# Expert feed-forward in rounds of token-count order, with 64-slot tiles as fp32 products on two column groups

## The edit

The experts are sorted by their number of tokens (`rank`), and work comes in 8 rounds, one for each expert in that order (`ROUNDS`, first the rank, then its tiles). The three largest have two tiles each, the five others one. Each round fetches its 33 pairs once, and splits them once for both tiles: 264 pairs in place of 363. So there are 11 tiles as before, of which 9 are `FULL`, the old form. Two are `HALF`: the third expert's second tile and the whole of the smallest expert. A HALF tile has 64 slots. Its products are fp32, straight from the fetched slot with no split; each has a stationary operand of 64 slots and 256 moving columns, and the two products of a 512-column block write partitions 0 to 63 and 64 to 127 (column groups 0 and 1) of the same 256 columns of a bank. Only in unit 5 (`q` = 5) is it one product with 128 stationary columns. Its inputs are `XEB` = `XEH` + `XEL`, its hidden values `HB` are copied unrounded.

The order of the rounds is ranks 0, 1, 2, 7, 3, 4, 5, 6. Gathers are always for two tiles but the last, hosted by rounds 0, 1, 2, 4 and 6; in rounds with two tiles they sit at pairs 23 to 26, two at a time. All expert fetches now take their address from registers and begin only after `rank`; SP reads eight numbers for it. The constants `LAST` (1 MB) are fetched just ahead of round 4's first pair. The w2 part does all of its first 512 output columns, then the second 512. In the first dispatch the gather and `spread` are for two tiles, and DVE splits no weights ahead of them (`pairs_to(2)` goes). ACT has the same loop as the one of PE below, with `pairs_to`, SiLU, the roundings and the copies of gathers at the same values of `r`; on DVE `pick` is at `r` = 5, the weighted copy of the first half at `r` = 27, `XEB` at 28 and `spread_kept` at 29. The core of the diff:

```diff
-OVERFLOW = 3
-SLOT_TILES = EXPERTS + OVERFLOW
+FULL, HALF = "full", "half"
+ROUNDS = ((0, (FULL, FULL)), (1, (FULL, FULL)), (2, (FULL, HALF)), (7, (HALF,)), (3, (FULL,)), (4, (FULL,)), (5, (FULL,)), (6, (FULL,)))
+TILES = [(k, rank, 1 if kind is HALF else n, kind) for k, (rank, kinds) in enumerate(ROUNDS) for n, kind in enumerate(kinds)]
+HOSTED = {0: 1, 1: 2, 2: 3, 4: 4, 6: 5}
+H = P // 2
...
-GATHERS = ((0, 1), (1, 1), (2, 2), (4, 2), (6, 2), (8, 2), (10, 1))
+GATHERS = ((0, 2), (2, 2), (4, 2), (6, 2), (8, 2), (10, 1))
...
+        def unit_bank(q, side):
+
+            return bank[2 * (q % 2) + side]
+
+        def down_bank(half, side):
+
+            return bank[2 * half + side]
...
+        def turned_bank(k, q, side):
+
+            return bank[2 * (q % 2) + (1 - side if alone(k) else side)]
...
+                    left = p - PAIR_SLOTS
+                    if FULL in kinds_of(left):
+                        sp.wait_ge(pair_taken, split_pair(left) + 1)
+                    if HALF in kinds_of(left):
+                        half_left(left)
...
+                if p == 0:
+
+                    sp.wait_ge(ranked, 1)
+                    which = [nc.values_load(idx8[0:1, 0, j:j + 1], engines=[mybir.EngineType.SP], min_val=0,
+                                            max_val=EXPERTS - 1,
+                                            skip_runtime_bounds_check_because="an index of one of the eight experts")
+                             for j in range(EXPERTS)]
...
+                if k == 4 and r == 0:
+                    sp.dma_start(LAST[:, :, :], final_rows).then_inc(last_in, 16)
+                sp.dma_start(pair(p), experts[bass.ds(which[ROUNDS[k][0]] * TILE_PAIRS + r, 1)]).then_inc(pair_loaded[p % PAIR_SLOTS], 16)
...
+                for t in range(2):
+                    ins = pe.matmul(bank[6][:, 0:EXPERTS], ONES[:, :], MASK[:, t, :], start=t == 0, stop=t == 1)
+                ins.then_inc(count_mm, 1)
+                pe.wait_ge(ranks_ready, 1)
+                pe.matmul(bank[6][:, 0:16], BEFORE[:, :], MASK[:, :, :].rearrange("p a b -> p (a b)"), start=True, stop=True)
+                pe.matmul(bank[6][:, 16:24], ONES[:, :], MASK[:, 0, :], start=True, stop=True).then_inc(place_mm, 1)
...
+            def unit_pair(k, p, q, kks, i, side, kind):
+
+                o, w = unit_bank(q, side), 2 * unit_width(q)
+                for kk in kks:
+                    at = kk * w % 1024
+                    if kind is FULL:
+                        ins = passes(p, at, w, o[:, 0:w], XEH[:, kk, i % 2, :], XEL[:, kk, i % 2, :], kk == 0, kk == KD - 1,
+                                     side == 0 and kk == kks[0])
+                    elif q < UNITS - 1:
+                        columns = pair(p)[:, at:at + 512].rearrange("p (a b c) -> p a b c", a=2, b=2)
+                        for g in range(2):
+                            ins = pe.matmul(o[g * H:(g + 1) * H, 0:T].rearrange("p (a c) -> p a c", a=2),
+                                            XEB[:, kk, g * H:(g + 1) * H], columns[:, :, g, :], start=kk == 0, stop=kk == KD - 1)
                     else:
+                        ins = pe.matmul(o[:, 0:T], XEB[:, kk, :], pair(p)[:, at:at + T], start=kk == 0, stop=kk == KD - 1)
+                    if kk == KD - 1:
+                        ins.then_inc(e_unit, 1)
+                if kind is HALF and kks[-1] < KD - 1:
+                    ins.then_inc(pair_read, 1)
...
+            def down_pair(k, p, blocks, i, side, kind):
+
+                for b in blocks:
+                    half, f = divmod(b, FH)
+                    o, at = down_bank(half, side), b % 2 * 512
+                    if kind is FULL:
+                        ins = passes(p, at, 512, o[:, :], HEH[:, side, f, :], HEL[:, side, f, :], f == 0, f == FH - 1,
+                                     side == 0 and b == blocks[0])
+                    else:
+                        for g in range(2):
+                            ins = pe.matmul(o[g * H:(g + 1) * H, 0:T], HB[:, f, :], pair(p)[:, at + g * T:at + (g + 1) * T],
+                                            start=f == 0, stop=f == FH - 1)
+                    if f == FH - 1:
+                        ins.then_inc(e_down, 1)
...
+                    elif r < 22 and r == 4 * q:
+
+                        if alone(k):
+                            pe.wait_ge(e_hidden, units_to(k, q - 2))
+                        else:
+                            pe.wait_ge(e_hl, units_to(k, q - 2))
+                    elif r >= 22:
+                        for b in (2 * r - 44, 2 * r - 43):
+                            if b == 0 and alone(k):
+                                pe.wait_ge(e_hidden, units_to(k, UNITS - 2))
+                            if b == 0 and not alone(k):
+                                pe.wait_ge(e_hl, units_to(k, UNITS - 2))
+                            if b < FH and b % 2 == 0:
+                                pe.wait_ge(e_hl, units_to(k, b // 2))
+                            if b == FH and hosted and not alone(k):
+
+                                pe.wait_ge(e_xe, moved_units(hosted + 1))
+                    if FULL in ROUNDS[k][1]:
+                        pe.wait_ge(pair_taken, split_pair(p) + 1)
+                    else:
+                        pe.wait_ge(pair_loaded[p % PAIR_SLOTS], 16 * (p // PAIR_SLOTS + 1))
+                    for i, side, kind in sides(k):
+                        if r < 22:
+                            per = 2 if q < UNITS - 1 else 4
+                            unit_pair(k, p, q, range((r - 4 * q) * per, (r - 4 * q + 1) * per), i, side, kind)
+                        else:
+                            down_pair(k, p, (2 * r - 44, 2 * r - 43), i, side, kind)
+                    if r == 3 and k:
+                        back_to_tokens(k - 1)
+                    if r in TURNED_AT:
+                        hidden_turned(k, TURNED_AT[r])
+                    if r == last_turn(k):
+                        hidden_turned(k, UNITS - 1)
+                    for n in gathers_at(k, r):
+                        gather(hosted, n)
+                    if r == 29 and k + 1 < len(ROUNDS):
+                        for i, _, _ in sides(k + 1):
+                            spread(i)
...
+                for n in range(8):
                     gather(0, n)
                 own_sums()
-                for i in range(SLOT_TILES):
-                    expert_tile(i)
-                back_to_tokens(SLOT_TILES - 1)
+                spread(0)
+                spread(1)
+                for k in range(len(ROUNDS)):
+                    expert_round(k)
+                back_to_tokens(len(ROUNDS) - 1)
...
+            def rank():
+
+                dve.wait_ge(count_mm, 1)
+                link(V.scalar_tensor_tensor(COUNT[:, :], bank[6][:, 0:EXPERTS], 8.0, cn("iota8"), ALU.mult, ALU.subtract))
+                link(V.max(RANKED[:, :], COUNT[:, :]))
+                link(V.max_index(idx8[:, 0, :], RANKED[:, :], COUNT[:, :]))
+                V.tensor_copy(IDXS[:, :], idx8[:, 0, :]).then_inc(ranked, 1)
+                dve.wait_ge(ranked, 1)
+                for t in range(2):
+                    ins = V.tensor_scalar(OH[:, t, :], IDXS[:, :], IDXF[:, 2 * t + 1:2 * t + 2], None, ALU.is_equal)
+                link(ins)
+                for t in range(2):
+                    ins = V.scalar_tensor_tensor(MASK[:, t, :], IDXS[:, :], IDXF[:, 2 * t:2 * t + 1], OH[:, t, :],
+                                                 ALU.is_equal, ALU.add)
+                ins.then_inc(ranks_ready, 1)
...
-                pairs_to(2)
+                tokens_low(0)
+                rank()
+                tokens_low(1)
                 dve.wait_ge(place_mm, 1)
-                r = bank[6]
-                V.tensor_copy(KEPT[:, :], r[:, 0:32]).then_inc(place_kept, 1)
+                V.tensor_copy(KEPT[:, 0:24], bank[6][:, 0:24]).then_inc(place_kept, 1)
                 dve.wait_ge(place_kept, 1)
                 V.scalar_tensor_tensor(PLACE[:, 0, :], KEPT[:, 0:8], 1.0, MASK[:, 0, :], ALU.add, ALU.mult)
                 link(V.scalar_tensor_tensor(PLACE[:, 1, :], KEPT[:, 8:16], 1.0, KEPT[:, 16:24], ALU.add, ALU.add))
                 link(V.tensor_tensor(PLACE[:, 1, :], PLACE[:, 1, :], MASK[:, 1, :], ALU.mult))
+                link(V.tensor_scalar(PLACE_MORE[:, :, :], PLACE[:, :, 0:3], -float(P), None, ALU.add))
                 pick(0)
-                for n in range(4):
-                    dve.wait_ge(xt_hi, n + 1)
-                    at = slice(n % 2 * 512, (n % 2 + 1) * 512)
-                    V.tensor_tensor(XTL[:, n // 2, at], bank[2 + n][:, :], XTH[:, n // 2, at].bitcast(F32),
-                                    ALU.subtract).then_inc(xt_lo, 1)
-                for n in range(2, 4):
+                pick(1)
+                tokens_low(2)
+                tokens_low(3)
...
+                spread_kept(0)
+                spread_kept(1)
...
+UNIT_AT = {3: 0, 7: 1, 11: 2, 15: 3, 19: 4, 21: 5}
```

(50 more changed lines are left out.)

480 lines of the change are left out of this document (258 added, 222 removed).

## The program it belongs to

```python
def swiglu_2(x, w1, w3, w2):
    return (jax.nn.silu(x @ w1) * (x @ w3)) @ w2

def moe_ffn(x, router_w, router_b, w1, w3, w2):
    logits = (x @ router_w).astype(jnp.float32) + router_b
    top_val, top_idx = lax.top_k(logits, TOP_K)
    weights = jax.nn.softmax(top_val, axis=-1)
    combine = jnp.sum(jax.nn.one_hot(top_idx, N_EXPERTS, dtype=jnp.float32) * weights[..., None], axis=-2)
    y = jnp.zeros_like(x)
    for e in range(N_EXPERTS):
        y = y + combine[..., e:e + 1].astype(x.dtype) * swiglu_2(x, w1[e], w3[e], w2[e])
    return y
```

## The kernel as it stood

| | us |
|---|---|
| median of 3 runs | 2577.34 (2576.32 to 2584.93) |
| the profiled execution, its own time | 2573.42 |
| its span | 2571.6 |
| PE busy | 2439.5 |
| DVE busy | 1690.1 |
| ACT busy | 1220.2 |
| mean granted clock of TensorE | 0.979 |
| first gather of the dispatch starts | 1982.47 |
| first product of the experts starts | 1992.88 |
| last product of the experts has ended | 2558.12 |

### Its profile

The page is one execution under the profiler, slowest core; times in us unless marked ns, Lnnn a source line. Parts: engine busy times, 40 slices in busy tenths (PEclk is TensorE's granted clock), DMA queues, the critical chain, the costliest instruction groups (busy, mean ns, idle before and its releaser), DMA issues.

```text
span 2571.6 us, 39507 instructions
## 1 busy us (share of the span) xinstructions
PE 2439.5 (95%) x14867; PEld 2048.0 (80%) x14867; DVE 1690.1 (66%) x3482; ACT 1220.2 (47%) x2118; POOL 0.2 (0%) x4
## 2 busy tenths in 40 slices
PE   7998899999888899999998999999998999999998
PEld 3853678888674899997897999987887788888886
DVE  3567553333567766656756666656857889889888
ACT  3236343223336655442303645542214688888876
POOL 0000000000000000000000000000000000000000
PEclk8999999999999999999999999999998999999999
DMA  8348423323224565543324565533324899999995
GB/s 321 98 142 288 139 83 98 102 92 98 69 95 164 177 197 186 176 135 95 103 73 137 169 194 180 163 95 96 95 75 155 288 328 358 333 331 351 350 342 212
DMA packets 196749, 461.99 MB, mean 180 GB/s; under 512 B 21840, under 2 KB 22096, under 8 KB 196048
## 3 DMA queue, kind: packets, MB, share of 16 engines
q1 hardware_dynamic: 196560, 459.47, 53.2%
HBM read 458.33 MB, written 1.05 MB: 179 GB/s over the span
## 4 chain that ended last, share of the span: by engine, by line
PE 88%; DVE 7%; DMA 1%; ACT 1%; issue 1%; SPq 0%; DVEq 0%; ACTq 0%
PE bank L778 11%; PE bank L777 11%; PE bank L774 11%; PE bank L999 8%; PE bank L1019 6%; PE bank L1022 6%; PE bank L1023 6%; PE bank L736 6%; PE bank L794 3%; PE bank L797 3%; PE bank L798 3%; PE bank L926 2%; PE bank L974 2%; PE bank L863 1%; DMA ring<-stream 1%
## 5 line engine op out<-in xcount | busy, mean ns | idle before, releaser
L2098 DVE TENSOR_TENSOR WL<-ring,WH 128x512 fp32r<-128x512 f32 x632 | 411.7, 687 | 247.3 <-ACT WH L1492 246.0
L1492 ACT ACTIVATE WH<-ring 128x512 fp32r<-128x512 f32 x632 | 375.1, 625 | 297.2 <-PE bank L774 204.7
L2155 DVE TENSOR_TENSOR WLE<-slots,WHE 128x1024 fp32r<-128x1024 f32 x363 | 439.0, 1222 | 65.9 <-ACT WHE L1492 58.5
L1492 ACT ACTIVATE WHE<-slots 128x1024 fp32r<-128x1024 f32 x363 | 382.8, 1060 | 80.3 <-PE bank L1019 79.8
L778 PE MATMUL bank<-AH,WL 128*128 128x256 f32 (+1 forms) x864 | 272.5, 315 | 0.0
L774 PE MATMUL bank<-AH,WH 128*128 128x256 f32 (+1 forms) x864 | 270.8, 313 | 1.3 <-DVE WL L2098 1.3
L777 PE MATMUL bank<-AL,WH 128*128 128x256 f32 (+1 forms) x864 | 271.9, 315 | 0.0
L999 PE MATMUL bank<-X,ring 128*128 128x256 f32 x1024 | 249.4, 391 | 5.4 <-ACT A L1492 5.4
L999 PEld LDWEIGHTS bank<-X,ring 128*128 128x128 f32 x1024 | 190.5, 193 | 41.1 <-issue 7.8
L1019 PE MATMUL bank<-WHE,XEH 128*128 128x512 f32 (+1 forms) x528 | 201.7, 382 | 4.0 <-DVE WLE L2155 2.5
L1023 PE MATMUL bank<-WLE,XEH 128*128 128x512 f32 (+1 forms) x528 | 197.1, 373 | 0.0
(11 more groups left out here) (333 smaller groups left out, 4824.5 us busy)
## 6 DMA issues: line engine op xcount, KB each, us to landing
ring<-stream SPq DMA_DIRECT2D x992, 256.0 KB, 2.7
slots<-experts SPq DMA_DIRECT2D x363, 512.0 KB, 5.3
con<-consts SPq DMA_DIRECT2D x1, 3204.0 KB, 12.8
X<-xin SPq DMA_DIRECT2D x1, 2048.0 KB, 10.3
par<-params SPq DMA_DIRECT2D x1, 1302.5 KB, 5.7
LAST<-final_rows SPq DMA_DIRECT2D x1, 1024.0 KB, 7.9
out<-ZO SPq DMA_DIRECT2D x4, 256.0 KB, 2.0
con<-consts SPq DMA_DIRECT2D x1, 132.0 KB, 2.9
```

The lines of the kernel that those rows point to most:

```text
L1492: return nc.scalar.activation(o, i, fn, **kw)
L2098: V.tensor_tensor(WL[:, s % SPLIT, :], ring[:, c % RING, :], WH[:, s % SPLIT, :].bitcast(F32), ALU.subtract).then_inc(w_taken, 1)
L2155: V.tensor_tensor(WLE[:, p % PAIR_SPLIT, :], pair(p), WHE[:, p % PAIR_SPLIT, :].bitcast(F32), ALU.subtract).then_inc(pair_taken, 1)
```

## On the chip

New time over old: 0.9962, so close to no change.

The changed kernel takes 2571.09 us (median of 11 runs, 2563.51 to 2575.34), the kernel before 2577.34 over 11 runs. The ratio is 0.9962, with a 95% interval of 0.9948 to 0.9977, which is 9.8 us less (5.9 to 13.4); the two medians alone lie 6.3 apart, inside that interval. The forecast was 2564.8, 12.5 us less. The prediction drew the line for faster at 2569.6, 7.7 us under the kernel before. The median is just over that line and the ratio's 9.8 is past it, so the measurement does not settle on which side of it the change falls.

What follows compares the result with a forecast made beforehand. PE, busy 95%, was taken as the bound. First product at 1999.0, 531.7 us of rounds and 14.9 of waits end at 2545.6, 12.5 us less; median forecast 2564.8, range 2550 to 2580 us.

Steps and rivals of the forecast that it cites:

- The bound: Experts' stage: PE never stops, so 99 fetches and 99 splits less are worth nothing.
- A HALF tile: Two HALF tiles: column groups run side by side, 0.455 us a block, saving 13.5 us each, together 27.
- Going in and out of column groups: Rounds 2 and 3: 39 changes of form at 0.11 us each cost 4.3 us, bounds 0 and 0.2 each.
- The start: Ahead of round 0: new mask, wider gather and later first split put the first product at 1999.0, 6.1 us later.
- (d): Start of round 0: the first products run at the lower clock, 2 us.
- (a): Rounds with two tiles: pair 22 waits for unit 4's residual, 1.3 us of idle PE in each of three.
- (b): Rounds with two tiles: pair 27 waits for all copies of the gather, 1.0 us idle in each of three.
- (c): Round 3 outruns the supply's 1.46 us a pair: 4.6 us idle before round 4, 1.4 at lower clock, 6.
- No overlap: Rival for HALF blocks: column groups do not run side by side, 2621 to 2633 us, slower; chance 0.08.
- the fetch as the pace: Rival for the whole stage: fetching was the pace after all, so 145 us go; chance 0.02.
- The supply does not pace the single rounds: Denies the rival that supply paces rounds 4 to 7, adding 6 us, 2571; chance 0.13.
- The clock: Rival for round 3: short gaps and half-wide operands halve the clock, 38 us more, 2603; chance 0.04.

Runs made afterwards that it cites:

- e2_all_full: Changed kernel with both HALF tiles made FULL, sorting and shared fetches and splits kept; ratio 1.0018 to the kernel before.
- e6_joints: In the changed kernel's two-tile rounds, unit 4's transposes one pair earlier, gather-copies wait moved to the second half's first block; ratio 0.9946 to the kernel before.
- e7_first_split: Changed kernel with DVE splitting the first two pairs ahead of the two spread copies; ratio 0.9946 to the kernel before.
- e1_last_early: Changed kernel with LAST fetched ahead of round 1's first pair and not round 4's; ratio 0.9959 to the kernel before.
- e3_half_last: Changed kernel with the round of the HALF tile alone placed last and not fourth; ratio 0.9946 to the kernel before.
- all four edits together: Changed kernel with e3_half_last, e6_joints, e7_first_split and round 2's tile order alternating so HALF parts meet; ratio 0.9872 to the kernel before.

## Looking back

### Why the prediction was right, and where it was off

*The bound.* PE bounds before and after. That the shared fetches and splits are worth nothing was right, and e2_all_full and the round length in e6_joints show it.

*A HALF tile.* 0.455 a block was forecast, 0.445 measured in round 3, and that round's work on PE took 38.1 us against 38.2.

*Going in and out of column groups* is the term that was mis-sized: 31 x 0.11 = 3.4 us were forecast in round 2, and at 0.32 it is 9.9. It makes round 2 98.8 and not 92.8 (90.5 and the joints). What failed is the reading of the attention's row. Its 1.02 us reach from the group's first start to the first start of the next line, and so they hold only the middle one of the three seams, 0.12 in round 2. The longer steps ahead of the group (0.32 and not 0.23) and behind the next product (0.34 and not 0.23) lie outside that distance. The attention has the first of them too: its group starts 0.20 us after the record ahead (785.21 to 785.41), where the records before lie 0.11 apart. The upper bound that I gave was 0.2, so the bounds were too narrow as well. The Trainium skill, TensorEngine Tiling (Array Packing), Key Properties, says that a change of mode drains the array. The trace agrees in that each change costs time, at the three seams above.

*The start.* The mask's detour cost 1.73 us up to the gather (forecast 1.6). But the first product was 3.96 later than before, not 6.1. The rest of the gather and the additions ran at the higher clock, which I had assumed low from the one execution of the kernel before. This is the timeline of PE behind the gather:

```profile
1994.73 1.24 PE L1125 MATMUL bank<-PICK,XTL 128*128 128x256 f32 x8 [0.18 <-ACT XEH L1589]
...
1997.40 0.40 PE L1133 MATMUL bank<-XTH,SAME 128*128 128x512 f32 x1
1997.64 0.40 PE L1133 MATMUL bank<-XTL,SAME 128*128 128x512 f32 x1
...
2003.46 0.47 PE L1059 MATMUL bank<-WHE,XEH 128*128 128x512 f32 x1 [1.80 <-DVE WLE L2291]
```

The sums step by 0.23 to 0.24 us; before they stepped by 0.43. All nine executions of changed kernels step so, that of e2_all_full too. Why the kernel before did not was not tested.

*The first products of round 0* (d): 2 us forecast for the lower clock, 1.6 measured, by the timelines beside e7_first_split.

*The joints* (a) and (b): 1.3 and 1.0 us forecast, 1.04 and 0.75 measured, three times each, in their places.

*Round 3 and the supply* (c): 4.6 idle and 1.4 at the lower clock forecast; 5.13 and 2.3 measured (round 4 took 55.2 and not 53.0). The first split of round 4 started 40.8 us into round 3, and the forecast had the pair land at 40.5. That the queue is the cause is shown: e1_last_early moved the 2.5 us of LAST out, and e3_half_last all of it. That the times lie so close is in part luck, as the queue did not bring a pair each 1.46 us. Two stretches of round 3 (length, busy PE, clock, DMA share, GB/s):

```profile
2315.00:2320.00 5.00, 5.00 (x44) 1.00 0.91 324
2325.00:2330.00 5.00, 5.00 (x44) 1.00 1.03 420
```

Until 2325 us it moved 352 GB/s or less, and SyncE waited 9.7 us for PE to release slots; from there to the end of the round it moved 406 to 420, a pair in some 1.28 us, with PE as busy as ahead.

Summed: the goings cost 6.5 more than forecast, round 3's end 1.4 more, the start 2.1 less, the joints 1.5 less and the first products 0.4 less. That is 3.9, against the 4.05 us by which the stage's 8.45 miss the forecast 12.5. That the total came so near is in part luck: 7.9 us of costs too low stand against 4.0 too high, and they have nothing to do with each other.

*The rivals.* No overlap fell with the row of 32 records, and the fetch as the pace with e2_all_full. The Trainium skill, TensorE: Matmul & The Clock Gate, Part 3, has weight loads overlap with running matmuls only where the row group differs; these two products differ in the column group alone, and 32 records of which each needs its own load lie 0.111 us apart on average, so the measurement decides against it here. The supply does not pace the single rounds, which took 49.1 and 52.7 as before. The clock stayed at 1.00 in round 3. A clock under 1 after 2004, which the prediction named as a sign of being wrong, did appear in rounds 0 and 4, but as the terms (d) and (c) of its own sum.

### What to carry to other kernels

Taking work off engines that wait for another one gave nothing here, even with 27% fewer fetches (264 and not 363) and 36% fewer splits (231): find the engine that never stops, and count only what the change takes from it. Where a light stage makes that engine outrun its supply, put it where nobody follows, and keep other transfers out of the queue behind it. Going into column groups and back costs at every seam, so lay such parts together. A stage of long rounds shows joints as idle time of 1 us that moving a transpose or a wait by one step removes: here that gave 5.9 us in three rounds, and all four edits together 20.8, more than the 8.45 of the change.

### What the runs showed of the hardware that I had not expected

Going from fp32r products on the whole array into fp32 products on two column groups and back costs 0.31 to 0.32 us on average (12 fewer goings in two pairs of kernels), and it is the column groups that cost, not the change from fp32r to fp32. Idle times of PE of 1.8 us ahead of the first product and of 2.6 and 5.1 us ahead of round 4 were followed by the lower clock, while those of 1.0 us in rounds 0 to 2 were not. The length alone does not decide it, as the kernel before shows in its first tile, where the steps stay at 0.23 behind 2.47 us:

```profile
2019.78 0.49 PE L1019 MATMUL bank<-WHE,XEH 128*128 128x512 f32 x1 [2.47 <-DVE WLE L2155]
2020.11 0.39 PE L1022 MATMUL bank<-WHE,XEL 128*128 128x512 f32 x1
2020.34 0.40 PE L1023 MATMUL bank<-WLE,XEH 128*128 128x512 f32 x1
```

What decides it was not tested. From 2325 us on the supply brought pairs at 406 to 420 GB/s, one in 1.28 us, faster than the 1.46 I had worked out from the single tiles; in those the DMA queue waited for slots for 359.0 of 497 us, so they did not show the supply's own pace. And the same code ahead of the router ended up to 15 us apart in ten profiled executions; what makes this was not looked into.
